# Moving the projection units between the slots of a state-space mixer, with the pairing of its decay tables one slot earlier

## The chip, the cores and the metric

The kernel runs on one core of a Trainium2 chip. The metric is the device time of one execution in microseconds. A core has five engines that run their own instruction streams and wait for each other by semaphores: TensorE (PE in the profile), VectorE (DVE), ScalarE (ACT), GpSimd (POOL) and SyncE (SP), which here issues nearly all DMA transfers.

## The reference

The program is two stacks of layers over one sequence of 512 tokens and width 1024. The change touches only the first layer, a state-space mixer with 32 heads in 8 groups that scans the sequence forwards and backwards in chunks of 128 tokens. Cut to what matters:

```python
z, xbc, dt = jnp.split(u @ w_in, [D_INNER, D_INNER + SSD_CONV_DIM], axis=-1)
xbc = jax.nn.silu(dwconv(xbc, conv_w, conv_b))          # 5 taps
xh, bm, cm = jnp.split(xbc, [D_INNER, D_INNER + SSD_GROUPS * SSD_STATE], axis=-1)
...
decay = jnp.exp(jnp.where(causal, cum[:, :, None] - cum[:, None], -jnp.inf))
y = einsum(cb[..., None] * decay, xdt) + einsum(cc, state) * jnp.exp(cum)
...
y = (y_forward + y_backward + xh * d_skip) * jax.nn.silu(z)
return rmsnorm(y per group, gnorm) @ w_out
```

## The kernel before, in words

**Units.** All large projections stream their weights through TensorE in *units*. A unit is 128x1024 weights in f32; ScalarE rounds it (`split_hi`, L137), VectorE takes the rest (`split_lo`, L147), and TensorE makes three products for each block (`mm3`, L79 to L81), 24 matmuls of 512 columns in a unit. A unit of the input projection gives one output tile (`stream`, 128x512); a unit of the output projection gives four tiles of six matmuls each. Tiles go round robin through three PSUM banks (`SB = 3`): tile t may start when tile t-3 has been read out (`bank_free`). Who reads a tile differs: a **z** tile is copied by ScalarE (L879); a **conv** tile is read by ScalarE for the centre tap (L866) and then by VectorE for four more taps (L992), and the last tap frees its bank; a tile of the **output** projection is added to `h` by VectorE (`close`, L960).

**Rounds and slots.** The mixer works in 10 rounds of 8 slots, and every engine's program is a walk over the same slots (i, k). In slot k TensorE first streams the unit planned for it and then does small matmuls. Round i streams the conv tiles of group i, while group g = i-1 is scanned and group f = i-2 is normalised and sent to the output projection. Before the change the order of units in a full round is: output half 1 of group i-3, conv 0, conv 1, z 1 of group i-1, output half 0 of group i-2, conv 2, conv 3, z 0 of group i (`SSD_AT`, `SSD_CONV`, `SSD_Z`).

**The decay tables.** For each group and chunk t, ScalarE cuts a table of both directions (`CUT`, L926, 8 instructions), GpSimd adds the two directions (the *join*, L712), and ScalarE takes the exponential (`DECAY`, L932). GpSimd also makes the masked products of the scanned group: two multiplications (L735) and an addition (L739) for chunk t in slot t+2, which VectorE multiplies with the decay table into `ssd_m` (L1070) in that slot. From that TensorE makes the output within the chunk (`y_intra`, L755), one slot later. VectorE also keeps the running state: a copy (L1079) in slot 3, then L1084 and L1087 in slots 4 and 5. TensorE's contributions to the state are L771, and the terms across chunks L786.

**Order in a slot.** VectorE in slot k: the conv tile of slot k-1, or the closing of the output tiles 1 to 3 of slot k-1; `split_lo` of the unit two ahead; closing of output tile 0; the residue of the normalised output (L1029, slot 3); `ssd_m`; the state; in slots 7 and 0 the assembly of a group's output (L974, L977). ScalarE: the conv or z tile of slot k-1, `split_hi`, the exponentials of `exp_cum` (L892), small work, cuts, decays. GpSimd: see `join_steps` below. All waits of an engine are in program order, so that what stands behind a waiting instruction waits too.

Of the kernel before, what the change touches and what calls it, by code (L numbers as in the profile page):

```python
# [15 lines left out]
ALU = mybir.AluOpType  # L16
# [276 lines left out]
def ssd_units(c, A):  # L293
# [8 lines left out]
    for i in range(NI):  # L302
        for k in range(NU):
# [4 lines left out]
            elif (i, k) in SSD_Z:  # L308
                g, p = SSD_Z[i, k]
                add_units(c, [kview(g * GW + p * P)], 1)  # L310
            elif k in SSD_CONV and i < SG:
                add_units(c, [kview((X0 + i * GW, X0 + i * GW + P, B0 + i * P, C0 + i * P)[SSD_CONV[k]])], 1)
            else:
                continue
# [5 lines left out]
def ssd_stage(nc, c, A, plan, gain):  # L320
# [8 lines left out]
    with ExitStack() as ctx:  # L329
# [273 lines left out]
        CONV = SSD_CONV  # L603
        CUT = {(0, 7): ((0, 0), (0, 1)), (1, 0): ((0, 2), (0, 3))}
        JOIN = {(1, 0): ((0, 0), (0, 1)), (1, 1): ((0, 2), (0, 3))}
        DECAY = {(1, 1): ((0, 0), (0, 1)), (1, 2): ((0, 2), (0, 3))}
        for g in range(1, SG):
            for t, cut, join, decay in ((0, (g, 3), (g, 4), (g, 5)), (1, (g, 4), (g, 5), (g, 6)),
                                        (2, (g, 5), (g, 6), (g + 1, 0)), (3, (g, 6), (g, 7), (g + 1, 1))):
                for table, slot in ((CUT, cut), (JOIN, join), (DECAY, decay)):  # L610
                    table[slot] = table.get(slot, ()) + ((g, t),)
# [80 lines left out]
        def _(pool):  # L692
# [15 lines left out]
            def join_steps(i, k):  # L708
                for pg, t in JOIN.get((i, k), ()):
                    pool.wait_ge(s_cut, 4 * pg + t + 1)  # L710
                    flat_steps = [steps[:, (4 * pg + t) % RING, d, :, :].rearrange("p h l -> p (h l)") for d in range(2)]
                    pool.tensor_tensor(flat_steps[0], flat_steps[0], flat_steps[1], ALU.add).then_inc(s_join, 1)  # L712

            for i, k in slots:
                g = i - 1
                if k == 0 and i - 2 in G:
                    complete(i - 2, 1)
                if g not in G:
# [21 lines left out]
                if k < 7:  # L740
                    join_steps(i, k)
# [2332 lines left out]
```

## Time and profile before

| | |
|---|---|
| time, median of 3 executions | 1795.95 us (1794.65 to 1796.39) |
| the profiled execution: its time, its span | 1796.39 us, 1794.7 us |
| TensorE busy over the span | 94% |
| this mixer's full rounds, counted from the first transpose | round 2: 59.4 us, rounds 3 to 7: 57.7 to 57.8 us each, from about 126 to 474 us |

The span runs from the first to the last instruction on the core; the time of an execution also holds what lies around it. Busy shares are means over many stages; a stage is read by its windows and by what each engine waits for. A row of the timeline gives the start, the duration, the engine and the line, what it writes and reads, how many like it were merged, and in brackets how long the engine was idle before it and what ended that.

### The profile page before, as it was taken

The page shows a single profiled execution, that of the slowest core. Times are in us where ns is not written, and L with a number is a line of the kernel's source. Part 1 is how long each engine was busy: PE and PEld are TensorE (multiplying, and loading weights), DVE is VectorE, ACT ScalarE, POOL GpSimd, SP SyncE. Part 2 cuts the span into 40 slices and gives each one's busy share as a digit, 9 for nine tenths or more (in the row PEclk, how much of TensorE's full clock was granted, in tenths as well). Part 3 has the DMA queues.
Part 4 walks back from the last instruction along what each step waited for, and adds up shares of the span by engine and source line. Part 5 has one row for each costly group of instructions (what it writes and reads, how often), then busy time and mean ns, then how long its engine had stood idle before and what let it go on. Part 6 is the DMA issues. An engine that isn't in the chain of part 4 may idle for free.

```text
span 1794.7 us, 20988 instructions
## 1 busy us (share of the span) xinstructions
PE 1691.4 (94%) x7944; PEld 1362.1 (76%) x7944; DVE 1132.1 (63%) x1520; ACT 842.1 (47%) x1365; POOL 372.8 (21%) x299
## 2 busy tenths in 40 slices
PE   6789999999969999999988899999899999999998
PEld 4677787777747778787866678887688688888886
DVE  5678877788767475756566767777556553434343
ACT  5666665666534354435344335456354442323232
POOL 0254554455541000000005212221220200000001
PEclk9899999999989999999998999999999999999999
DMA  3543444344212222222222323222233333333331
GB/s 105 170 139 120 129 118 129 128 134 126 77 34 82 59 71 71 75 78 71 59 72 63 82 59 83 64 72 89 82 90 99 94 92 97 94 94 102 97 94 71
DMA packets 260106, 164.58 MB, mean 92 GB/s; under 512 B 26909, under 2 KB 249286, under 8 KB 258982
## 3 DMA queue, kind: packets, MB, share of 16 engines
q1 hardware_dynamic: 260006, 163.25, 31.6%
q8 instruction: 63, 1.03, 0.2%
q14 instruction: 37, 0.30, 0.1%
HBM read 160.86 MB, written 2.36 MB: 91 GB/s over the span
## 4 chain that ended last, share of the span: by engine, by line
PE 76%; DVE 10%; ACT 6%; issue 3%; POOL 2%; DMA 2%; SPq 1%; ACTq 0%; DVEq 0%; POOLq 0%
PE stream L79 21%; PE stream L81 21%; PE stream L80 21%; DVE weights_lo L147 2%; ACT weights_hi L137 1%; PE q L786 1%; PE q L1974 1%; PE q L1998 1%; PE q L79 1%; PE q L81 1%; PE q L80 1%; PE q L813 1%; POOL h_sum_of_squares L220 1%; PE q L755 1%; PE q L771 1%
## 5 line engine op out<-in xcount | busy, mean ns | idle before, releaser
L79 PE MATMUL stream<-u_lo,weights_hi 128*128 128x512 f32 (+2 forms) x1312 | 534.0, 407 | 17.5 <-DVE h L960 6.0
L81 PE MATMUL stream<-u_hi,weights_hi 128*128 128x512 f32 (+2 forms) x1312 | 516.6, 394 | 0.0
L80 PE MATMUL stream<-u_hi,weights_lo 128*128 128x512 f32 (+2 forms) x1312 | 516.6, 394 | 0.0
L137 ACT ACTIVATE weights_hi<-weights_raw 128x1024 fp32r<-128x1024 f32 (+4 forms) x269 | 268.9, 1001 | 470.8 <-PE stream L81 442.8
L147 DVE TENSOR_TENSOR weights_lo<-weights_raw,weights_hi 128x1024 fp32r<-128x1024 f32 (+4 forms) x269 | 326.4, 1215 | 254.8 <-ACT weights_hi L137 254.4
L79 PEld LDWEIGHTS stream<-u_lo,weights_hi 128*128 128x128 f32 (+2 forms) x1312 | 248.7, 190 | 83.9 <-issue 16.3
L80 PEld LDWEIGHTS stream<-u_hi,weights_lo 128*128 128x128 f32 (+2 forms) x1312 | 248.9, 190 | 55.0 <-issue 5.1
L81 PEld LDWEIGHTS stream<-u_hi,weights_hi 128*128 128x128 f32 (+2 forms) x1312 | 248.2, 189 | 55.4 <-issue 0.7
L217 POOL COPY h_sum_of_squares<-h_squares 128x512 f32<-128x512 f32 x5 | 3.2, 649 | 798.9 <-ACT h_squares L205 798.9
L79 PE MATMUL stream<-mlp_a_lo,weights_hi 128*128 128x512 f32 x256 | 100.2, 391 | 0.0
L81 PE MATMUL stream<-mlp_a_hi,weights_hi 128*128 128x512 f32 x256 | 99.7, 389 | 0.0
L80 PE MATMUL stream<-mlp_a_hi,weights_lo 128*128 128x512 f32 x256 | 99.6, 389 | 0.0
L712 POOL TENSOR_TENSOR ssd_cum_steps<-ssd_cum_steps 128x512 f32<-128x512 f32 x32 | 54.4, 1699 | 153.6 <-ACT ssd_cum_steps L926 153.6
L735 POOL TENSOR_TENSOR ssd_work<-ssd_cb,ssd_dt_cols 128x512 f32<-128x512 f32 x64 | 75.3, 1198 | 37.1 <-DVE ssd_m L1070 31.5
L926 ACT ACTIVATE ssd_cum_steps<-ssd_cum_steps,ssd_cum_at_cols 128x128 f32<-128x128 f32 x256 | 77.9, 390 | 3.5 <-DMA ssd_cum_steps<-ssd_cum_rows 3.5
L2849 DVE SCALAR_TENSOR_TENSOR mlp_relu<-stream,h_squares 128x512 f32<-128x512 f32 x32 | 22.1, 691 | 70.2 <-PE stream L81 70.1
L1943 POOL TENSOR_TENSOR mix_conv<-mix_conv,att_tap_products 128x512 f32<-128x512 f32 x30 | 40.2, 1342 | 121.7 <-ACT att_tap_products L2057 119.7
L79 PE MATMUL stream<-ssd_y_lo,weights_hi 128*128 128x512 f32 x128 | 53.6, 419 | 11.4 <-DVE ssd_y_lo L1029 6.4
L220 POOL TENSOR_TENSOR h_sum_of_squares<-h_sum_of_squares,h_squares 128x512 f32<-128x512 f32 x34 | 48.8, 1435 | 72.2 <-ACT h_squares L205 70.4
L992 DVE SCALAR_TENSOR_TENSOR ssd_x<-stream,params,ssd_x 128x510 f32<-128x510 f32 (+1 forms) x64 | 47.8, 749 | 24.7 <-ACT ssd_x L866 23.0
L992 DVE SCALAR_TENSOR_TENSOR ssd_bc<-stream,params,ssd_bc 128x510 f32<-128x510 f32 (+1 forms) x64 | 47.9, 749 | 24.0 <-ACT ssd_bc L866 22.3
L2126 DVE SCALAR_TENSOR_TENSOR q<-mix_z,params,q 128x512 f32<-128x512 f32 x76 | 57.1, 751 | 1.7
(460 smaller groups left out, 2894.9 us busy)
## 6 DMA issues: line engine op xcount, KB each, us to landing
weights_raw<-in_w_mlp_dram SPq DMA_DIRECT2D x64, 512.0 KB, 3.9
weights_raw<-in_ssd_w_in_dram SPq DMA_DIRECT2D x48, 512.0 KB, 4.1
weights_raw<-in_gla_w_in_dram SPq DMA_DIRECT2D x40, 512.0 KB, 3.8
ssd_cum_steps<-ssd_cum_rows SPq DMA_DIRECT2D x32, 512.0 KB, 5.0
weights_raw<-in_w_in_dram SPq DMA_DIRECT2D x29, 512.0 KB, 3.8
ssd_exp_cum<-ssd_cum_pairs SPq DMA_DIRECT2D x16, 512.0 KB, 7.9
weights_raw<-in_ssd_w_out_dram SPq DMA_DIRECT2D x16, 512.0 KB, 3.6
weights_raw<-in_gla_w_out_dram SPq DMA_DIRECT2D x13, 512.0 KB, 3.4
```

The lines of the kernel that those rows point to most:

```text
L79: pe.matmul(out, lh, rl, start=first, stop=False, skip_group_check=skip)
L80: pe.matmul(out, ll, rh, start=False, stop=False, skip_group_check=skip)
L81: return pe.matmul(out, lh, rh, start=False, stop=last, skip_group_check=skip)
L137: act.activation(w_view(c, n)[0], raw_view(c, n), ACT.Copy).then_inc(c.w_rounded, 1)
L147: dve.tensor_tensor(lo, raw_view(c, n), hi.bitcast(F32), ALU.subtract).then_inc(c.w_split, 1)
L220: pool.tensor_tensor(acc[:, :], acc[:, :], c.sq[:, n % 2, :], ALU.add).then_inc(c.square_added, 1)
L712: pool.tensor_tensor(flat_steps[0], flat_steps[0], flat_steps[1], ALU.add).then_inc(s_join, 1)
L735: pool.tensor_tensor(ways[d].rearrange("p (h l) -> p h l", h=HPG), again(cbm[:, d, t * P:(t + 1) * P], HPG), spread(head(dtc, d, t, g), P) ...
L926: last = act.activation(steps[:, r, d, h, :], steps[:, r, d, h, :], ACT.Relu, scale=-1.0, bias=at_cols[:, t, col:col + 1])
L992: ins = dve.scalar_tensor_tensor(out=dst[:, a:b], in0=src[:, a + o:b + o], scalar=tap(tp, ct), in1=dst[:, a:b], op0=ALU.mult, op1=ALU.add)
L1943: pool.tensor_tensor(acc[:, LAST, :], acc[:, LAST, :], prod[:, e % 2, :], ALU.add)\
L2126: dve.scalar_tensor_tensor(out=dst, in0=src, scalar=par[:, w:w + 1], in1=q[4][:, :], op0=ALU.mult, op1=ALU.add).then_inc(s_tap, 1)
```

## The change

The units keep their number and size but stand in other slots. A full round becomes: z 0 and z 1 of group i-1 (slots 0 and 1), conv 0 and conv 1 (slots 2 and 3), output half 0 of group i-2 (slot 4), conv 2 and conv 3 (slots 5 and 6), output half 1 of group i-2 (slot 7). GpSimd joins a decay table in the slot in which ScalarE cuts it, at the front of its slot, where it was one slot later behind the masked products; the exponential follows one slot later. The exponentials of `exp_cum` move from slots 4 and 5 to slots 2 and 5.

```diff
-SSD_AT = {(g, half): (g + 2 + half, 4 - 4 * half) for g in range(SG) for half in range(2)}
-SSD_AT[SG - 1, 1] = (SG + 1, 7)
-SSD_CONV = {1: 0, 2: 1, 5: 2, 6: 3}
-SSD_Z = {(g, 7): (g, 0) for g in range(SG)}
-SSD_Z.update({(g + 1, 3): (g, 1) for g in range(SG)})
+SSD_AT = {(g, half): (g + 2, 4 + 3 * half) for g in range(SG) for half in range(2)}
+SSD_AT[SG - 2, 1] = (SG + 1, 0)
...
-            elif (i, k) in SSD_Z:
-                g, p = SSD_Z[i, k]
-                add_units(c, [kview(g * GW + p * P)], 1)
-            elif k in SSD_CONV and i < SG:
+            elif k in (0, 1) and 0 < i <= SG:
+                add_units(c, [kview((i - 1) * GW + k * P)], 1)
+            elif k in (2, 3, 5, 6) and i < SG:
...
-        CONV = SSD_CONV
+        CONV = {2: 0, 3: 1, 5: 2, 6: 3}
         CUT = {(0, 7): ((0, 0), (0, 1)), (1, 0): ((0, 2), (0, 3))}
-        JOIN = {(1, 0): ((0, 0), (0, 1)), (1, 1): ((0, 2), (0, 3))}
-        DECAY = {(1, 1): ((0, 0), (0, 1)), (1, 2): ((0, 2), (0, 3))}
+        DECAY = {(1, 0): ((0, 0), (0, 1)), (1, 1): ((0, 2), (0, 3))}
         for g in range(1, SG):
-            for t, cut, join, decay in ((0, (g, 3), (g, 4), (g, 5)), (1, (g, 4), (g, 5), (g, 6)),
-                                        (2, (g, 5), (g, 6), (g + 1, 0)), (3, (g, 6), (g, 7), (g + 1, 1))):
+            for t, cut, decay in ((0, (g, 3), (g, 4)), (1, (g, 4), (g, 5)), (2, (g, 5), (g, 6)),
+                                   (3, (g, 6), (g + 1, 0))):
...
             for i, k in slots:
                 g = i - 1
                 if k == 0 and i - 2 in G:
                     complete(i - 2, 1)
+                for pg, t in CUT.get((i, k), ()):
+                    pool.wait_ge(s_cut, 4 * pg + t + 1)
+                    flat_steps = ...
+                    pool.tensor_tensor(flat_steps[0], flat_steps[0], flat_steps[1], ALU.add).then_inc(s_join, 1)
                 if g not in G:
-                    join_steps(i, k)
                     continue
                 if k == 7:
-                    join_steps(i, k)
                     complete(g, 0)
...
-                if k < 7:
-                    join_steps(i, k)
...
-                if k in (4, 5) and g in G:
-                    p = k - 4
+                if k in (2, 5) and g in G:
+                    p = (k - 2) // 3
                     act.wait_ge(s_el, 32 * (g + 1))
```

## Rows read from the trace of the kernel before

**Rows 1.** The page: span, and each engine's busy time.
```profile
span 1794.7 us, 20988 instructions
PE 1691.4 (94%) x7944; PEld 1362.1 (76%) x7944; DVE 1132.1 (63%) x1520; ACT 842.1 (47%) x1365; POOL 372.8 (21%) x299
```

**Rows 2.** TensorE's waits from 16 to 545 us: total, times, longest.
```profile
PE stream L79 <- DVE h L960: 11.0, 8, 2.7
PE q L827 <- ACT ssd_bc L939: 7.7, 1, 7.7
...
PE q L827 <- DVE ssd_state_parts L977: 3.8, 1, 3.8
PE q L755 <- DVE ssd_m L1070: 3.0, 1, 3.0
...
PE q L771 <- DVE ssd_state L1079: 2.2, 1, 2.2
```

**Rows 3.** TensorE's timeline: the first transpose (slot 0) of three rounds.
```profile
125.78 0.46 PE L827 MATMUL q<-ident,ssd_x 128*128 128x128 f32 x2 [3.85 <-DVE ssd_state_parts L977]
...
185.20 0.30 PE L827 MATMUL q<-ident,ssd_x 128*128 128x128 f32 x1
...
242.95 0.30 PE L827 MATMUL q<-ident,ssd_x 128*128 128x128 f32 x1
```

**Rows 4.** TensorE's timeline, slots 2 to 5 of round 4.
```profile
257.86 1.02 PE L771 MATMUL q<-ssd_xw,ssd_b_tok 128*128 128x256 f32 x4
258.54 0.58 PE L79 MATMUL stream<-u_lo,weights_hi 128*128 128x512 f32 x1
...
264.22 1.02 PE L771 MATMUL q<-ssd_xw,ssd_b_tok 128*128 128x256 f32 x4
...
265.76 0.50 PE L79 MATMUL stream<-ssd_y_lo,weights_hi 128*128 128x512 f32 x1
...
273.95 0.47 PE L79 MATMUL stream<-u_lo,weights_hi 128*128 128x512 f32 x1 [1.00 <-DVE h L960]
```

**Rows 5.** ScalarE's timeline, slot 3 of round 4: the cut.
```profile
260.64 2.44 ACT L926 ACTIVATE ssd_cum_steps<-ssd_cum_steps,ssd_cum_at_cols 128x128 f32<-128x128 f32 x8
```

**Rows 6.** GpSimd's timeline, slots 3 to 6 of round 4.
```profile
257.97 2.04 POOL L735 TENSOR_TENSOR ssd_work<-ssd_cb,ssd_dt_cols 128x512 f32<-128x512 f32 x2 [4.18 <-DVE ssd_m L1070]
260.09 1.29 POOL L739 TENSOR_TENSOR ssd_work<-ssd_work 128x512 f32<-128x512 f32 x1
263.16 2.21 POOL L712 TENSOR_TENSOR ssd_cum_steps<-ssd_cum_steps 128x512 f32<-128x512 f32 x1 [1.77 <-ACT ssd_cum_steps L926]
266.06 3.02 POOL L735 TENSOR_TENSOR ssd_work<-ssd_cb,ssd_dt_cols 128x512 f32<-128x512 f32 x2 [0.69 <-DVE ssd_m L1070]
...
276.02 1.29 POOL L712 TENSOR_TENSOR ssd_cum_steps<-ssd_cum_steps 128x512 f32<-128x512 f32 x1 [3.82 <-ACT ssd_cum_steps L926]
```

**Rows 7.** VectorE's timeline, slots 2 to 4 of round 4.
```profile
257.15 0.68 DVE L1070 TENSOR_TENSOR ssd_m<-ssd_work,ssd_cum_steps 128x512 f32<-128x512 f32 x1
258.87 3.10 DVE L992 SCALAR_TENSOR_TENSOR ssd_x<-stream,params,ssd_x 128x510 f32<-128x510 f32 x4 [1.04 <-ACT ssd_x L866]
261.89 1.22 DVE L147 TENSOR_TENSOR weights_lo<-weights_raw,weights_hi 128x1024 fp32r<-128x1024 f32 x1
...
265.84 0.68 DVE L1079 COPY ssd_state<-q 128x512 f32<-128x512 f32 x1
```

**Rows 8.** Windows: us, busy us of PE, PEld, DVE, ACT, POOL, granted clock, DMA.
```profile
121.90:125.70 3.80, 0.03 (x1) 0.00 (x0) 1.68 (x3) 3.77 (x5) 2.29 (x3) 1.00 0.08 29
126.00:129.40 3.40, 3.40 (x18) 3.40 (x17) 1.32 (x1) 1.00 (x3) 3.18 (x3) 0.50 0.21 50
```

**Rows 9.** Line L656, the loads of exp_cum: issue to landing.
```profile
DMA to landing us min/median/max: 6.4/7.9/9.4
```

**Rows 10.** ScalarE's timeline: slot 7 of round 0, and round 8.
```profile
64.80 1.06 ACT L137 ACTIVATE weights_hi<-weights_raw 128x1024 fp32r<-128x1024 f32 x1 [1.46 <-DMA weights_raw<-in_ssd_w_in_dram]
...
497.28 2.00 ACT L892 ACTIVATE ssd_exp_cum<-ssd_exp_cum 128x1024 f32<-128x1024 f32 x2 [9.22 <-DMA ssd_exp_cum<-ssd_cum_pairs]
```

More of the change, by code:

```diff
@@ L307, in ssd_units @@
                 add_units(c, [v], 4)
-            elif (i, k) in SSD_Z:
-                g, p = SSD_Z[i, k]
-                add_units(c, [kview(g * GW + p * P)], 1)
-            elif k in SSD_CONV and i < SG:
-                add_units(c, [kview((X0 + i * GW, X0 + i * GW + P, B0 + i * P, C0 + i * P)[SSD_CONV[k]])], 1)
+            elif k in (0, 1) and 0 < i <= SG:
+                add_units(c, [kview((i - 1) * GW + k * P)], 1)
+            elif k in (2, 3, 5, 6) and i < SG:
+                add_units(c, [kview({2: X0 + i * GW, 3: X0 + i * GW + P, 5: B0 + i * P, 6: C0 + i * P}[k])], 1)
             else:
@@ L602, in ssd_stage @@
         G = range(SG)
-        CONV = SSD_CONV
+        CONV = {2: 0, 3: 1, 5: 2, 6: 3}
         CUT = {(0, 7): ((0, 0), (0, 1)), (1, 0): ((0, 2), (0, 3))}
-        JOIN = {(1, 0): ((0, 0), (0, 1)), (1, 1): ((0, 2), (0, 3))}
-        DECAY = {(1, 1): ((0, 0), (0, 1)), (1, 2): ((0, 2), (0, 3))}
+        DECAY = {(1, 0): ((0, 0), (0, 1)), (1, 1): ((0, 2), (0, 3))}
         for g in range(1, SG):
-            for t, cut, join, decay in ((0, (g, 3), (g, 4), (g, 5)), (1, (g, 4), (g, 5), (g, 6)),
-                                        (2, (g, 5), (g, 6), (g + 1, 0)), (3, (g, 6), (g, 7), (g + 1, 1))):
-                for table, slot in ((CUT, cut), (JOIN, join), (DECAY, decay)):
-                    table[slot] = table.get(slot, ()) + ((g, t),)
+            for t, cut, decay in ((0, (g, 3), (g, 4)), (1, (g, 4), (g, 5)), (2, (g, 5), (g, 6)),
+                                   (3, (g, 6), (g + 1, 0))):
+                CUT[cut] = CUT.get(cut, ()) + ((g, t),)
+                DECAY[decay] = DECAY.get(decay, ()) + ((g, t),)
         def conv_tile(g, j):
@@ L706, in complete @@
                 pool.tensor_tensor(y[:, p, :], y[:, p, :], zs[:, g % 2, p, :], ALU.mult).then_inc(s_fin, 1)
[L708 to L712, printed above, removed]
             for i, k in slots:
@@ L717, in _ @@
                     complete(i - 2, 1)
+                for pg, t in CUT.get((i, k), ()):
+                    pool.wait_ge(s_cut, 4 * pg + t + 1)
+                    flat_steps = [steps[:, (4 * pg + t) % RING, d, :, :].rearrange("p h l -> p (h l)") for d in range(2)]
+                    pool.tensor_tensor(flat_steps[0], flat_steps[0], flat_steps[1], ALU.add).then_inc(s_join, 1)
                 if g not in G:
-                    join_steps(i, k)
                     continue
                 if k == 7:
-                    join_steps(i, k)
                     complete(g, 0)
@@ L872, in _ @@
                     act.activation(flat(et), q[0][:, 0:NT * 64], ACT.Exp).then_inc(s_a, 1)
-                if (pi, pk) in SSD_Z:
+                if pk in (0, 1) and pi - 1 in G:
                     t = tile_of(pi, pk)
-                    zg, p = SSD_Z[pi, pk]
                     act.wait_ge(c.tile_done, t + 1)
-                    if zg >= 2:
-                        act.wait_ge(s_fin, 6 * (zg - 1))
-                    act.activation(zs[:, zg % 2, p, :], bank(c, t)[:, :], ACT.Copy)\
+                    if pi >= 3:
+                        act.wait_ge(s_fin, 6 * (pi - 2))
+                    act.activation(zs[:, (pi - 1) % 2, pk, :], bank(c, t)[:, :], ACT.Copy)\
                        .then_inc(c.bank_free[t % SB], 1)
@@ L940, in _ @@
                     if g in G:
-                        act.wait_ge(*free_value(c, tile_of(i, 3)))
+                        act.wait_ge(*free_value(c, tile_of(i, 1)))
                         act.activation(zs[:, g % 2, :, :], zs[:, g % 2, :, :], ACT.Silu).then_inc(s_zsilu, 1)
```

## The prediction, as written before the changed kernel had run

> **What bounds the kernel now.** I read the page first: TensorE is busy 94% of the span and no other engine is over 63% [rows 1], so the question in each stage is what TensorE waits for. Then I took its waits over the mixer that the change touches. From 16 to 545 us they are few [rows 2]: one wait for ScalarE's silu before the first scanned group (7.7), one before the second (3.8), eight for a closed output tile (11.0 in all), and a few at the end. Then I read the timeline by rounds. A full round takes 242.95 - 185.20 = 57.75 us [rows 3], and in such a round the only gap of TensorE is 1.00 us ahead of the unit of slot 5, which waits for the closing of output tile 1 [rows 4]. Rounds 2 to 7 all have this gap. So TensorE sets the pace, its own work is about 56.7 us a round, and the change neither adds nor removes a matmul. All it can win in these six rounds is 1.0 us each; what it can lose is any new wait. The rest of the reading is therefore: who frees the bank that each unit now needs, and when.
>
> **The banks in the new order.** A tile needs the bank of the tile three before it. Before, the output unit of slot 4 follows a z tile, which ScalarE reads at once. Now it follows conv 0 and conv 1: its second tile needs the bank of conv 0, and its third that of conv 1, freed by VectorE's last tap in slot 4. The second output unit, in slot 7, in the same way follows conv 2 and conv 3. I count time from the end of the stream of slot 2 (257.86 in rows 4, called 0 here).
>
> **When TensorE wants that bank.** Slot 3's stream begins at 258.54, ends at 264.22, and the output unit begins at 265.76: 7.90 [rows 4]. That order of work is the same after the change. Half a unit is half of 5.68, so the third tile is wanted at 7.90 + 2.84 = 10.7.
>
> **When VectorE frees it.** Conv 1's taps stand at the front of VectorE's slot 4, behind all of its slot 3, and slot 3 holds `ssd_m` for chunk 1 (L1070) and the state copy (L1079). `ssd_m` needs GpSimd's masked product for chunk 1. Before, GpSimd made it early, in its idle time. Now GpSimd must first do the join, and the join waits for ScalarE's cut of the same slot. The cut ends at 260.64 + 2.44 = 263.08, or 5.2 [rows 5]. ScalarE's work ahead of it in slot 3 is the same as before, only the conv tile's number differs. Then:
> - the join: 2.21 where it ran beside VectorE's L1029, as it will again, 1.29 alone [rows 6]. I take 2.2, as its surroundings are the first row's: to 7.5.
> - the masked product: 2.04 + 0.08 + 1.29 = 3.4 [rows 6], VectorE being idle then: to 10.9.
> - `ssd_m` 0.68 and the state copy 0.68, which overlap a little: to 12.2 [rows 7].
> - four taps, 3.10 [rows 7]: to 15.3. The release adds about 0.1: 15.4.
>
> The new wait of TensorE is 15.4 - 10.7 = 4.7 us. Bounds: with the join at 1.29 it is 3.8; with L735 at 3.02 as in its slower row [rows 6] it is 5.7.
>
> **What is late next.** `split_lo` (1.22, rows 7) and the closing of tile 0 come after the taps, so tile 3 would wait another 0.4. Slot 5's unit needs tile 1 closed; VectorE gets to it some 4.5 us after the taps, TensorE is still some 6 us away with the rest of the unit and its small matmuls. So today's 1.00 us goes. In slots 4 and 5 the same chain (cut, join, masked product, `ssd_m`) repeats. Chunk 2 has the cover of TensorE's own delay. Chunk 3 leaves VectorE about 3.3 us late at conv 2, whose bank nobody wants before slot 7, and about 1.2 us late at conv 3, which is wanted 5.4 us after its stream's end. There it just suffices: I reckon 0.7 us of small waits in slots 7 and 0, where the output unit of slot 0 has 0.5 now. That is +0.2; 0 at best, 2.5 if VectorE and GpSimd slow each other in slots 5 and 6.
>
> **The clock.** The granted clock was 1.00 through the 3.85 us gap before 125.78, and 0.50 (1.2 in place of 2.4 GHz) for the 3.4 us after it [rows 3, 8]. That round took 185.20 - 125.78 = 59.42 against 57.75: 1.67 us. The 1.00 us gaps cost nothing of this kind. The new gap is longer than 3.85, so I add 1.7 a round; it swallows the 0.4 of tile 3. Bounds: 0.4 if no clock is lost, 3.4 if the low clock lasts twice as long.
>
> The Trainium skill, "TensorE: Matmul & The Clock Gate", section "Why this matters for your kernels", tells one to leave no long gaps between bursts of matmuls, since TensorE goes back to its lower rate. That rule speaks against this change, and the trace agrees at 125.78; by it all six rounds pay, and if only every second one paid, the sum would be some 4 us lower.
>
> **A full round:** 4.7 + 1.7 + 0.2 - 1.0 = +5.6 us; times 6 (rounds 2 to 7): +33.6.
>
> **Costed at nothing.** The decay exponentials come a slot earlier and are ready well ahead of their use. SyncE's queue keeps its order: in a full round the conv units, the table loads and the output unit of slot 4 have the same place in the sequence as before, or stand one unit away. The exponential of `exp_cum` in slot 2 asks for a load that is issued only after VectorE's `split_lo` of slot 1 and needs 7.9 us, at most 9.4 [rows 9]. ScalarE will wait for it about 3 us, and behind it stand the norm's L910 and L913, for which VectorE's L1060 waits, and `ssd_m` of chunk 0. I reckon that VectorE is then 0.7 us late at conv 0. The idle time of VectorE behind the join covers it; without that cover it would cost 0.7.
>
> **The edges.** Round 0 has no unit in slot 7 now. ScalarE's 1.46 us wait for a load and its L137 of 1.06 [rows 10] leave the path to the silu for which TensorE waits 7.7 [rows 2]: -2.4 (0 to -2.5). Round 1 has no output unit. Its wait before L771 (2.2, rows 2) stays, longer by some 0.3; the wait before round 2's transposes (3.8) splits in two, since z 0 now comes after the last small matmuls rather than ahead of them: +1.2 in all (0 to +3). In round 8 nothing is cut, so no join holds GpSimd. The reload of `exp_cum`, for which ScalarE sat 9.22 us [rows 10], is issued two slots sooner, and the 3.0 us wait before L755 [rows 2] shrinks, but a wait for the norm of group 6 grows: -2 (-4 to +3). Edges together: -3.2.
>
> **Sum:** +33.6 - 3.2 = +30.4 on the profiled execution's 1796.39 (0.4 over the median, the highest of the three): 1827.
>
> **The rivals.**
> - *The clock stays up.* The gap comes but the clock is not lost: 1.3 less a round, 1819. For it: a 2.2 us gap cost nothing visible. Against: 3.85 us did.
> - *The lateness rolls on.* The chunk 3 chain makes VectorE late enough at conv 3 that the unit of slot 7 waits some 2.3 us too: +14, 1841. For it: my cover there is only about a tenth of a microsecond, and rows with both engines at work are slower. Against: TensorE's delay in slot 4 gives every other engine time.
> - *Faster.* The third output tile does not wait, because conv 1's bank is free by 10.7. Then only -1.0 + 0.2 a round and the edges stay: -4.8 - 3.2 = -8, 1788. It decides at the point where the chain from cut to last tap is 4.7 us shorter than I have it. Against: every link has a row, and each engine runs in order.
> - *No change.* A wait of about 1.5 us without clock loss, cancelled by the 1.0 gap that goes and the edges: 1796. It needs the chain 3 us shorter.
>
> **How the numbers follow.** Chances: forecast 0.58, clock stays 0.14, rolls on 0.20, faster 0.04, no change 0.04. The forecast's own bounds are 1827 - 13 (short join, 6 x 0.9, and no clock loss, 6 x 1.3) and + 16 (slower L735, 6 x 1.0, and the low clock twice as long in every round, 6 x 1.7). The range 1811 to 1845 takes in the first three cases and leaves the tails of the third and the last two out. A measurement of this kernel can tell about 0.2% (3.6 us) from no change. Slower by more than that: the first three cases, 0.92; faster 0.04; same 0.04.
>
> **What would show each step.** In rounds 2 to 7 of the changed kernel: a wait of TensorE before L79 of the output unit's third tile of some 4.7 us, ended by VectorE's L992; the join L712 starting right behind the cut L926, with L735 behind it and VectorE idle before L1070 in slot 3; the 1.00 us wait for L960 gone; a granted clock of 0.50 after each long gap; rounds of 63.3 us. The prediction is wrong if the third tile does not wait, if the clock holds, or if TensorE also waits over 1 us in slot 7.

## The result

The changed kernel takes 1843.74 us (median of four executions, 1839.36 to 1845.85) against 1795.41 us of the kernel before in the same comparison: a ratio of 1.0266 [1.0245, 1.0287]. The prediction said 1827 with a range of 1811 to 1845, so the time is slower as forecast and inside the range, but only 1.3 us below its upper end; two of the four executions lie above it. The profiled execution is the lowest of the four, 1839.36 us; everything below is read from it, span against span: 1837.6 - 1794.7 = +42.9 us, where the prediction had +30.4. Of the medians' difference, 48.3 us, some 5 us are therefore not in this account.

The page of the changed kernel, span and busy time of each engine, answers to [rows 1]:

```profile
span 1837.6 us, 20988 instructions
PE 1703.0 (93%) x7944; PEld 1368.1 (74%) x7944; DVE 1107.7 (60%) x1520; ACT 842.0 (46%) x1365; POOL 362.3 (20%) x299
```

The instruction counts are the same. TensorE is busy for 11.6 us more although it executes the same matmuls, and idle for about 31 us more. Its waits from 16 to 600 us (total, times, longest), which answer to [rows 2], say for what:

```profile
PE stream L79 <- DVE ssd_x L980: 33.2, 6, 5.6
PE stream L79 <- DVE ssd_y_lo L1017: 6.8, 3, 5.2
PE q L744 <- DVE ssd_m L1058: 5.7, 2, 4.6
PE q L760 <- DVE ssd_state L1067: 5.3, 1, 5.3
PE stream L79 <- DVE h L948: 5.0, 2, 2.7
PE q L816 <- ACT ssd_bc L927: 4.8, 1, 4.8
PE q L775 <- DVE ssd_state_parts L965: 4.3, 2, 3.6
```

The first row is the new wait: six times about 5.5 us, once in each of rounds 2 to 7, before a matmul that streams into a bank which the last conv tap (now L980) frees. The closed output tile of slot 5, for which the kernel before waited in every round, is gone from rounds 2 to 7. The fourth row and all but 0.7 us of the last belong to round 1. The second, third and fifth belong to the rounds from 8 on, but for 0.5 us of the second. The sixth is the silu at the start, 4.8 where it was 7.7.

**Where the time went.** The first transposes of the rounds, and one TensorE gap with the work of the other engines ahead of it, from the changed kernel's timeline (start, duration, engine, line, what is written and read, how many, and in brackets the idle time ahead and what ended it). These rows answer to [rows 3 to 7]:

```profile
70.08 0.47 PE L816 MATMUL q<-ident,ssd_x 128*128 128x128 f32 x1 [4.79 <-ACT ssd_bc L927]
129.23 0.30 PE L816 MATMUL q<-ident,ssd_x 128*128 128x128 f32 x1 [0.50 <-DVE ssd_state_parts L965]
193.86 0.30 PE L816 MATMUL q<-ident,ssd_x 128*128 128x128 f32 x1
518.10 0.30 PE L816 MATMUL q<-ident,ssd_x 128*128 128x128 f32 x1
...
273.90 1.02 PE L760 MATMUL q<-ssd_xw,ssd_b_tok 128*128 128x256 f32 x4
276.68 2.44 ACT L914 ACTIVATE ssd_cum_steps<-ssd_cum_steps,ssd_cum_at_cols 128x128 f32<-128x128 f32 x8
279.08 1.22 DVE L1017 TENSOR_TENSOR ssd_y_lo<-ssd_y,ssd_y_hi 128x1024 fp32r<-128x1024 f32 x1
279.19 2.23 POOL L710 TENSOR_TENSOR ssd_cum_steps<-ssd_cum_steps 128x512 f32<-128x512 f32 x1 [12.64 <-ACT ssd_cum_steps L914]
281.39 2.03 POOL L726 TENSOR_TENSOR ssd_work<-ssd_cb,ssd_dt_cols 128x512 f32<-128x512 f32 x2
281.80 0.50 PE L79 MATMUL stream<-ssd_y_lo,weights_hi 128*128 128x512 f32 x1
283.50 1.29 POOL L730 TENSOR_TENSOR ssd_work<-ssd_work 128x512 f32<-128x512 f32 x1
284.75 1.26 POOL L710 TENSOR_TENSOR ssd_cum_steps<-ssd_cum_steps 128x512 f32<-128x512 f32 x1
284.83 1.74 DVE L1058 TENSOR_TENSOR ssd_m<-ssd_work,ssd_cum_steps 128x512 f32<-128x512 f32 x1 [4.53 <-POOL ssd_work L730]
286.49 0.68 DVE L1067 COPY ssd_state<-q 128x512 f32<-128x512 f32 x1
287.09 3.09 DVE L980 SCALAR_TENSOR_TENSOR ssd_x<-stream,params,ssd_x 128x510 f32<-128x510 f32 x4
290.23 0.79 PE L79 MATMUL stream<-ssd_y_lo,weights_hi 128*128 128x512 f32 x1 [5.42 <-DVE ssd_x L980]
```

Read the chain from the bottom. TensorE starts the third output tile at 290.23, right behind the taps of conv 1. VectorE could begin these at 287.09 because `ssd_m` stood before them, and ahead of `ssd_m` it sat idle for 4.53 us until GpSimd's masked product was there. GpSimd itself had been idle for 12.64 us, since its first instruction of slot 3 was the join, and the join waits for the cut of the same slot (276.68 + 2.44 = 279.12).

The windows of the changed kernel (start:end, length, busy time of PE, PEld, DVE, ACT and POOL, granted clock, DMA share, GB/s): round 4, the stretch behind its gap, rounds 2 to 7 together, and round 1.

```profile
258.99:323.60 64.61, 59.19 (x285) 46.70 (x285) 41.80 (x60) 35.90 (x65) 27.34 (x23) 0.95 0.38 114
290.30:294.90 4.60, 4.60 (x11) 3.63 (x12) 4.57 (x8) 0.00 (x0) 0.00 (x0) 0.50 0.52 153
129.23:518.10 388.87, 355.11 (x1704) 280.02 (x1705) 254.43 (x360) 214.95 (x390) 165.42 (x133) 0.95 0.38 111
70.08:129.23 59.15, 49.73 (x232) 40.02 (x233) 37.26 (x48) 39.85 (x81) 27.56 (x22) 0.89 0.43 125
```

The same windows of the kernel before (round 4, rounds 2 to 7, round 1):

```profile
242.95:300.70 57.75, 56.74 (x285) 45.09 (x285) 45.62 (x61) 35.97 (x65) 29.16 (x23) 1.00 0.43 128
125.78:473.94 348.16, 342.01 (x1704) 272.22 (x1705) 272.60 (x358) 214.62 (x389) 175.36 (x133) 1.00 0.42 124
73.90:125.78 51.88, 45.83 (x233) 37.67 (x233) 38.12 (x48) 39.43 (x80) 27.56 (x22) 0.96 0.40 124
```

A round is now 64.61 us for 57.75: TensorE's idle time in it rose from 1.01 to 5.42, and its busy time from 56.74 to 59.19. The second part is the clock: the granted clock is 0.50 (1.2 of 2.4 GHz) for the 4.6 us behind the gap. Over the whole span the 42.9 us are:

| stretch | before | after | difference | forecast |
|---|---|---|---|---|
| to the first transpose | 73.90 | 70.08 | -3.8 | -2.4 |
| round 1 | 51.88 | 59.15 | +7.3 | +1.2 |
| rounds 2 to 7 | 348.16 | 388.87 | +40.7 | +33.6 |
| round 8 on, to the last unit of the normalised output | 64.82 | 66.64 | +1.8 | -2 |
| the rest | 1255.91 | 1252.88 | -3.0 | 0 |

The last stretch holds nothing of the change. In the thirteen profiles of this study it lies between 1252.8 and 1255.9 us with no order in it, so its 3.0 is taken for scatter.

### The profile page after: what moved, and what is told of

It reads as the page before. It is cut to its first block, busy times and chain, and to the rows that moved or that the text cites. A ratio compares the mean times of both kernels' runs of the same rounds, so it can differ in the third digit from the quotient of the medians.

```text
span 1837.6 us, 20988 instructions
## 1 busy us (share of the span) xinstructions
PE 1703.0 (93%) x7944; PEld 1368.1 (74%) x7944; DVE 1107.7 (60%) x1520; ACT 842.0 (46%) x1365; POOL 362.3 (20%) x299
## 4 chain that ended last, share of the span: by engine, by line
PE 65%; DVE 12%; issue 9%; ACT 6%; POOL 5%; DMA 2%; SPq 1%; ACTq 0%; POOLq 0%; DVEq 0%
PE stream L79 18%; PE stream L81 18%; PE stream L80 18%; ACT weights_hi L137 2%; DVE weights_lo L147 2%; POOL ssd_work L726 2%; PE q L775 1%; DVE ssd_x L980 1%; PE q L1962 1%; PE q L1986 1%; DMA ssd_exp_cum<-ssd_cum_pairs 1%; POOL ssd_work L730 1%; PE q L79 1%; PE q L81 1%; PE q L80 1%
## 5 line engine op out<-in xcount | busy, mean ns | idle before, releaser
L79 PE MATMUL stream<-ssd_y_lo,weights_hi 128*128 128x512 f32 x128 | 61.0, 477 | 45.2 <-DVE ssd_x L980 33.2
L710 POOL TENSOR_TENSOR ssd_cum_steps<-ssd_cum_steps 128x512 f32<-128x512 f32 x32 | 45.3, 1416 | 232.4 <-ACT ssd_cum_steps L914 232.4
L1058 DVE TENSOR_TENSOR ssd_m<-ssd_work,ssd_cum_steps 128x512 f32<-128x512 f32 x32 | 31.2, 975 | 68.8 <-POOL ssd_work L730 68.8
L79 PEld LDWEIGHTS stream<-ssd_y_lo,weights_hi 128*128 128x128 f32 x128 | 28.4, 222 | 58.5 <-DVE ssd_x L980 35.7
```

What stands on the lines that cost most here:

```text
L79: pe.matmul(out, lh, rl, start=first, stop=False, skip_group_check=skip)
L1058: dve.tensor_tensor(mm[:, t % 2, :, :].rearrange("p h l -> p (h l)"), work[:, t % 2, :], steps[:, (4 * g + t) % RING, 0, :, :].rearrange(" ...
```

## The experiments

The theory from the trace: the price is made by GpSimd's join standing first in its slot and waiting for a cut of that slot; the new places of the units only decide which of TensorE's banks is late; and the clock adds a fixed price for each gap. The first rival: the new places by themselves (an output unit behind two conv tiles) are the fault. The second: the exponentials of `exp_cum`, moved ahead of the data they need. All ratios are to the kernel before, timed on the same chip.

| kernel | units | join | exponentials in slots | us | ratio [95%] |
|---|---|---|---|---|---|
| new slots only | new | late | 4, 5 | 1793.88 | 0.9999 [0.9990, 1.0009] |
| old GpSimd | new | late | 2, 5 | 1810.59 | 1.0094 [1.0079, 1.0109] |
| products first | new | same slot, last | 2, 5 | 1819.71 | 1.0140 [1.0125, 1.0155] |
| join first, old slots | old | same slot, first | 4, 5 | 1822.72 | 1.0157 [1.0142, 1.0172] |
| old exponentials | new | same slot, first | 4, 5 | 1833.01 | 1.0222 [1.0207, 1.0238] |
| the change | new | same slot, first | 2, 5 | 1843.74 | 1.0266 [1.0245, 1.0287] |

### The products ahead of the join

On the changed kernel. The join stays in the slot of its cut, but behind the masked products, in rounds that scan a group.

```diff
+            def join_steps(i, k):
                 for pg, t in CUT.get((i, k), ()):
                     pool.wait_ge(s_cut, 4 * pg + t + 1)
...
                 if k == 7:
+                    join_steps(i, k)
                     complete(g, 0)
...
+                if k < 7:
+                    join_steps(i, k)
```

> The changed kernel, with one thing undone: within a slot GpSimd makes the masked products first and joins the table behind them (the join stays in the slot of its cut). Theory 'join first' (the join holds GpSimd until the cut is done, and with it the masked product of chunk 1, ssd_m and conv 1's taps): the wait of TensorE for L980 in the output unit falls from 5.5 us to 1 us or less in rounds 2 to 7, the clock stays up, rounds of about 58 us instead of 64.8, time 1788 to 1800. Rival 'unit order' (a conv tile right ahead of the output unit is late by itself, the join only adds): 2 to 3 us of the wait stay, time 1808 or more. Rival 'exponentials' (ScalarE's wait for exp_cum in slot 2 is what makes the slot late): no change, 1840.

Measured: 1819.71 us, 24 us off the changed kernel, but short of the expected recovery. Rounds 2 to 7 take 369.73 us (before: 348.16). TensorE's waits from 130 to 470 us:

```profile
PE stream L79 <- DVE ssd_x L986: 12.2, 6, 2.0
PE stream L79 <- DVE h L954: 7.3, 9, 0.9
PE stream L79 <- DVE ssd_y_lo L1023: 3.6, 5, 1.1
```

The long gap has shrunk from 5.5 to 2.0 us, so half of the loss was the order within GpSimd's slot. Of the wait for the taps 2.0 us stay, and 1819.71 lies where the rival "unit order" had put it: by this kernel alone that rival still stands. The next two kernels decide it.

### GpSimd as before

On the changed kernel. The tables of join and decay and `join_steps` are those of the kernel before (join one slot later, exponential of the decay two). What is left of the change is the new slots and the moved exponentials.

```diff
+        JOIN = {(1, 0): ((0, 0), (0, 1)), (1, 1): ((0, 2), (0, 3))}
+        DECAY = {(1, 1): ((0, 0), (0, 1)), (1, 2): ((0, 2), (0, 3))}
...
+            for t, cut, join, decay in ((0, (g, 3), (g, 4), (g, 5)), (1, (g, 4), (g, 5), (g, 6)),
+                                        (2, (g, 5), (g, 6), (g + 1, 0)), (3, (g, 6), (g, 7), (g + 1, 1))):
+                for table, slot in ((CUT, cut), (JOIN, join), (DECAY, decay)):
```

> The changed kernel with all of GpSimd's old timing: products first, the join one slot behind its cut, the exponential two slots behind. Only the new slots of the units and the exponentials of exp_cum in slots 2 and 5 are left. Theory 'join first': the same as with the join behind the products in the same slot, within 3 us, 1788 to 1800. Rival 'unit order': 1808 or more in both. If it is faster than e1 by more than 3 us, the join in the same slot costs something of its own even behind the products.

Measured: 1810.59 us; rounds 2 to 7 take 362.31 us. TensorE's waits from 130 to 470 us:

```profile
PE stream L79 <- DVE ssd_x L987: 7.1, 6, 1.2
PE stream L79 <- DVE h L955: 7.0, 6, 1.2
PE stream L79 <- DVE ssd_y_lo L1024: 6.9, 6, 1.5
```

and ScalarE's exponential of slot 2 in the timeline of that kernel:

```profile
320.79 1.06 ACT L887 ACTIVATE ssd_exp_cum<-ssd_exp_cum 128x1024 f32<-128x1024 f32 x1 [3.69 <-DMA ssd_exp_cum<-ssd_cum_pairs]
```

Two things follow. Against the kernel with the products first it is 9.1 us faster: the join in the slot of its cut, with the decay's exponential behind it, costs that much even behind the products, where at most 3 us had been expected. Of the 7.4 us in rounds 2 to 7, 4.3 are busy time of TensorE, as the granted clock falls in two of the six rounds there and in none here. And with the join late there is still a loss of 16 us against the kernel before, which again is in the range of the rival "unit order". It stands in three small waits a round (1.2 us each on average), all for VectorE. ScalarE sits 3.69 us for a load ahead of the exponential of slot 2.

### Only the new slots

The kernel above with the exponentials back in slots 4 and 5. Against the kernel before, this has nothing but the new places of the units.

```diff
-                if k in (2, 5) and g in G:
-                    p = (k - 2) // 3
+                if k in (4, 5) and g in G:
+                    p = k - 4
```

> As e2 (all of GpSimd's old timing, new slots of the units), and the exponentials of exp_cum back in slots 4 and 5 too: of the change only the new slots of the units are left. In e2 TensorE waits 0.9 to 1.5 us a round for ssd_y_lo ahead of the output unit. Theory 'the cover is gone' (with the join no longer idling VectorE, the wait for the load in slot 2 reaches TensorE): that wait goes, 6 x 1.1, and the time is about 1804. Rival 'slots alone' (the wait for ssd_y_lo comes from the new place of conv 0, ahead of it on VectorE): 1810 as in e2.

Measured: 1793.88 us in ten executions, ratio 0.9999 [0.9990, 1.0009]; rounds 2 to 7 take 346.71 us. TensorE's waits from 130 to 470 us are one of 0.8 us a round, where the kernel before had 1.0:

```profile
PE stream L79 <- DVE ssd_x L987: 4.9, 6, 0.8
```

The new places by themselves cost nothing over the whole kernel, so the first rival falls. (They are not free everywhere: round 1 takes 55.23 us here, 3.3 more than before, and an earlier start and the rounds behind it give that back.) And what lies between this kernel and the last, the places of the exponentials, costs 1810.59 - 1793.88 = 16.7 us, 15.6 of them in rounds 2 to 7. That is more than the expected 6.6 us: not only the wait for `ssd_y_lo` went but also that for the closing, and the one for the taps fell from 1.2 to 0.8 us. The prediction had costed it at nothing.

### The old exponentials under the changed kernel

The same two lines on the changed kernel, join first.

> The changed kernel with the exponentials of exp_cum back in slots 4 and 5. In the changed kernel ScalarE waits 2 to 3 us in slot 2 for their load. Theory 'covered' (VectorE idles 3 to 4 us behind the join in slot 3, so that lateness of slot 2 is made up there): 1838 to 1846, no change against the changed kernel. Rival 'not covered': 1 us a round and more off, 1834 or less.

Measured: 1833.01 us, ratio 1.0222 [1.0207, 1.0238], whose interval does not touch the changed kernel's [1.0245, 1.0287]. Not the "no change" that was expected. Rounds 2 to 7 take 381.65 us, 1.2 less a round. TensorE's waits from 130 to 470 us:

```profile
PE stream L79 <- DVE ssd_x L980: 21.8, 5, 4.4
```

The gap is 4.4 in place of 5.5 us. The timeline of this kernel around `ssd_m` of chunk 1 shows why:

```profile
346.46 0.69 DVE L1058 TENSOR_TENSOR ssd_m<-ssd_work,ssd_cum_steps 128x512 f32<-128x512 f32 x1 [4.53 <-POOL ssd_work L730]
347.18 1.26 POOL L710 TENSOR_TENSOR ssd_cum_steps<-ssd_cum_steps 128x512 f32<-128x512 f32 x1 [0.76 <-DVE ssd_m L1058]
```

`ssd_m` takes 0.69 us here and 1.74 in the changed kernel. In the changed kernel GpSimd's join of chunk 1 begins at 284.75, 0.08 us before `ssd_m` (284.83), and `ssd_m` ends only 0.56 us after that join does (286.01). Here the exponential in slot 4 holds ScalarE's cut of chunk 1 back, the join comes behind `ssd_m`, and nothing overlaps.

### The join of chunk 1 made to wait for `ssd_m`

On the changed kernel, GpSimd in slot 4 waits for `ssd_m` of chunk 1 before it joins. The exponentials stay where the change put them. This takes the overlap away and nothing else.

```diff
                 for pg, t in CUT.get((i, k), ()):
+                    if k == 4 and g in G:
+                        pool.wait_ge(s_m, 4 * g + 2)
                     pool.wait_ge(s_cut, 4 * pg + t + 1)
```

> The changed kernel, with one wait more: GpSimd's join of chunk 1 (slot 4) waits until VectorE's ssd_m of chunk 1 is done. In the changed kernel that join starts 0.1 us before ssd_m, which then takes 1.74 us instead of 0.69; with the exponentials back in slots 4 and 5 (e5) ScalarE's cut is 1 us later, the join too, and ssd_m takes 0.69. Theory 'contention' (this overlap is what e5 saved): ssd_m 0.69 again, TensorE's wait for L980 4.4 us instead of 5.5, rounds of 63.6 us, about 1835. Rival 'late slot 2' (the wait of ScalarE for the load in slot 2 is what e5 saved): the time stays at 1843.

Measured: 1838.10 us, ratio 1.0244 [1.0230, 1.0258]. The gap (first fence, TensorE's waits from 130 to 470 us) and the two instructions (second fence, timeline):

```profile
PE stream L79 <- DVE ssd_x L982: 22.9, 5, 4.6
PE stream L79 <- DVE ssd_y_lo L1019: 1.0, 2, 0.5
```

```profile
349.75 0.69 DVE L1060 TENSOR_TENSOR ssd_m<-ssd_work,ssd_cum_steps 128x512 f32<-128x512 f32 x1 [3.30 <-POOL ssd_work L732]
350.53 1.26 POOL L712 TENSOR_TENSOR ssd_cum_steps<-ssd_cum_steps 128x512 f32<-128x512 f32 x1 [0.81 <-DVE ssd_m L1060]
```

The overlap explains 0.9 us of the gap (5.5 to 4.6) and 384.30 against 388.87 us in rounds 2 to 7. The whole time moved in the expected direction, but its interval overlaps the changed kernel's: the saving is shown in the trace and not by the times. Between this kernel and the one with the old exponentials 384.30 - 381.65 = 2.7 us are left in these rounds, nearly all of it idle time of TensorE (its busy time is 355.6 and 355.5): the gap is 0.2 us longer each time, and the two waits for `ssd_y_lo` (1.0 us), which the kernel with the old exponentials does not have, point to the late slot 2 of the rival. No run separates these.

### The join first in the old slots

On the kernel before: only the join moves to the front of the slot of its cut, and the decay with it. This is the other half of "which part alone".

```diff
-        JOIN = {(1, 0): ((0, 0), (0, 1)), (1, 1): ((0, 2), (0, 3))}
-        DECAY = {(1, 1): ((0, 0), (0, 1)), (1, 2): ((0, 2), (0, 3))}
+        DECAY = {(1, 0): ((0, 0), (0, 1)), (1, 1): ((0, 2), (0, 3))}
...
+                for pg, t in CUT.get((i, k), ()):
+                    pool.wait_ge(s_cut, 4 * pg + t + 1)
+                    ...
-                if k < 7:
-                    join_steps(i, k)
```

> The kernel before, with its old slots of the units, but the join at the front of the slot of its cut, as in the changed kernel, and the exponential one slot behind. Theory 'both are needed' (the chain from the cut is late by some 5 us, but it only costs that where a bank hangs on it; in the old order the output unit's third tile needs a z tile's bank): VectorE is late, output tile 3 waits some 2 us for the closing of tile 0, the 1.0 us wait in slot 5 goes: +1 us a round, time about 1802 (1796 to 1812). Rival 'the join alone' (late masked products cost the same whatever the order of the units): 1830 to 1845.

Measured: 1822.72 us, ratio 1.0157 [1.0142, 1.0172]: about 20 us more than was expected. Rounds 2 to 7 take 372.63 us. Its longest gap in the timeline of round 4, and a window just behind that gap:

```profile
285.02 0.50 PE L79 MATMUL stream<-ssd_y_lo,weights_hi 128*128 128x512 f32 x1 [2.21 <-DVE h L953]
```

```profile
285.90:289.30 3.40, 3.40 (x12) 2.27 (x12) 1.62 (x4) 1.96 (x3) 1.63 (x2) 0.50 0.83 300
```

The two waits, 2.21 and 0.75 us in each of rounds 3 to 7 (2.19 and 2.35 in round 2), replace the 1.0 of before. The time lies between what the theory had (1802) and what its rival had (1830 or more). The expectation had left out that the clock could fall behind such gaps. It fell in every round, 0.50 for 3.4 us: in rounds 3 to 7 right behind the gap of 2.2 us, and in round 2 only behind the second one. The join first is thus bad in either order of the units. The new places add to it, though they cost nothing without it: they turn its lateness from a wait of 3.0 us a round into one of 4.4 with the exponentials where they were (1822.72 to 1833.01 us), and of 5.5 in the changed kernel.

### TensorE kept at work in the gap

On the changed kernel. TensorE does 20 more matmuls of 128x512 ahead of the third output tile in rounds 2 to 7, into a bank of the small matmuls that nobody reads then. This is added work whose result is thrown away.

```diff
         t = c.tiles_before[n] + j
+        if fill and j == 2:
+            fill(hi[:, 0, 0:P], xh(0))
...
+            def fill_gap(w, x):
+                for _ in range(20):
+                    pe.matmul(q[4][:, :], w, x, start=True, stop=True)
```

> The changed kernel with 20 matmuls of 512 columns more (4.5 us at full clock, their result is not used) between the second and the third tile of the output unit of slot 4, in rounds 2 to 7: work added where TensorE waits. Theory 'the clock is part of the price': the granted clock stays at 1.00 in these rounds, the wait falls to about 1 us, rounds of 62.5 us instead of 64.8, some 13 us faster than the changed kernel, 1830. Rival 'only the wait costs': nothing gained, 1843 or a little more.

Measured: 1830.54 us, ratio 1.0200 [1.0182, 1.0217]. With more work the kernel is 13 us faster than the changed one. The window of its round 4:

```profile
256.03:319.08 63.05, 61.86 (x305) 48.76 (x305) 42.73 (x60) 35.87 (x65) 27.60 (x23) 1.00 0.40 118
```

The granted clock is 1.00 throughout, and the gap left is 1.1 us. Rounds 2 to 7 take 378.57 us: 1.7 less a round than the changed kernel. That is the price of the clock, by time, with the wait for VectorE left as it was.

### The small gap of the old slots filled

On the kernel with the join first in the old slots: 8 such matmuls between the third and the fourth output tile (condition `j == 3`, range of 8). It asks whether the 2.2 us gap pays for the clock.

```diff
+        if fill and j == 3:
+            fill(hi[:, 0, 0:P], xh(0))
...
+                for _ in range(8):
+                    pe.matmul(q[4][:, :], w, x, start=True, stop=True)
```

> As e3 (old slots, join first), with 8 matmuls of 512 columns (1.8 us at full clock, result not used) between tile 2 and tile 3 of the output unit in rounds 2 to 7. In e3 TensorE's gap there is only 2.2 us, and yet the granted clock is 0.50 for 3.4 us after each. Theory 'a 2.2 us gap costs the clock': the clock stays up in these rounds, the wait falls to 0.4 us, rounds of 59.9 us instead of 61.6, about 1812. Rival: the clock falls for another reason or its price is nothing: 1822 as in e3.

Measured: 1825.77 us, ratio 1.0167 [1.0152, 1.0183]; it did not become faster. The wait had not been removed but moved by one unit, to the first tile of slot 5 (timeline):

```profile
284.23 0.50 PE L79 MATMUL stream<-ssd_y_lo,weights_hi 128*128 128x512 f32 x1 [0.41 <-DVE h L960]
289.69 0.47 PE L79 MATMUL stream<-u_lo,weights_hi 128*128 128x512 f32 x1 [2.35 <-DVE h L960]
```

But by luck it answers a like question. A gap of 2.33 to 2.35 us stands in each of the six rounds; behind it the granted clock stayed at 1.00 in rounds 2 and 3 and fell in rounds 4 to 7. Windows of round 3 (clock kept) and round 4 (clock lost):

```profile
193.18:254.82 61.64, 58.86 (x292) 46.54 (x293) 42.08 (x61) 35.95 (x65) 28.84 (x23) 1.00 0.41 120
254.82:318.08 63.26, 60.47 (x292) 47.67 (x293) 42.06 (x61) 35.96 (x65) 29.75 (x23) 0.97 0.40 117
```

The same program and the same wait, and 63.26 - 61.64 = 1.6 us between them, all of it in TensorE's busy time. It is the second measure of the clock's price.

### The taps ahead of the wait

On the changed kernel. VectorE's `ssd_m` of chunk 1 and the state copy move from slot 3 behind the taps of slot 4, so that the taps which free the bank no longer stand behind GpSimd.

```diff
+                if g in G:
+                    if k == 2:
+                        masked(0)
+                    if k == 4:
+                        masked(1)
+                        keep_state(0)
+                    if k in (4, 5):
+                        masked(k - 2)
+                        keep_state(k - 3)
```

> The changed kernel, join still first, but VectorE does ssd_m of chunk 1 and the state copy in slot 4, behind conv 1's taps, split_lo and the closing of tile 0, instead of in slot 3 ahead of them. This takes the waiting instruction from in front of the taps and leaves everything else late. Theory (only what stands ahead of the taps on VectorE costs the 5.5 us): the wait for L980 falls to about 1 us; the closings of slot 5 become late instead, some 2 us in front of slot 5's unit; time 1812 to 1825. Rival (GpSimd's lateness reaches TensorE by whatever way): 1835 to 1845.

Measured: 1838.34 us, ratio 1.0254 [1.0238, 1.0270]. The expected gain did not come. TensorE's waits from 130 to 470 us:

```profile
PE stream L79 <- DVE h L948: 20.0, 10, 3.7
PE stream L79 <- DVE ssd_y_lo L1017: 4.4, 5, 1.5
```

The wait for the taps is gone, and one for the closing of the output tiles stands at the next unit, 3.7 us in every round. `ssd_m` still waits for GpSimd, only later in VectorE's program, and now the closings wait behind it. GpSimd's lateness reaches TensorE by whichever bank VectorE frees next.

### The gap of the kernel before, removed

On the kernel before. The prediction read the 1.00 us wait of slot 5 [rows 4] as the closing of output tile 1 coming too late. Here that tile is closed at the end of VectorE's slot 4, behind `ssd_m`, and not in slot 5.

```diff
-                    for j in range(1, 4):
+                    for j in range(2 if pk == 4 and pi < SG else 1, 4):
                         close(pi, pk, j)
...
+                if k == 4 and i < SG and (i, k) in SSD_OUT:
+                    close(i, k, 1)
```

> The kernel before, with one thing moved: in rounds 2 to 7 VectorE closes output tile 1 in slot 4, right behind ssd_m of chunk 2, and no longer behind the state update in slot 5. The 1.00 us wait of TensorE for it, once a round, should go: 6 us off, 1788 to 1790. Rival: TensorE finds another wait (tile 2's closing for the unit of slot 6, or the state) and the time stays within 2 us of 1794.

Measured: 1787.56 us, ratio 0.9967 [0.9957, 0.9977], faster than both kernels. Round 4 and rounds 2 to 7 in its windows:

```profile
241.02:297.73 56.71, 56.69 (x284) 45.15 (x285) 45.03 (x61) 35.97 (x65) 29.17 (x23) 1.00 0.43 131
125.93:467.86 341.93, 341.76 (x1704) 272.45 (x1705) 269.07 (x358) 214.61 (x389) 174.79 (x133) 1.00 0.43 126
```

TensorE is busy for 56.69 of 56.71 us. So the whole of what a new order could win in rounds 2 to 7 was 348.16 - 341.93 = 6.2 us, as [rows 3, 4] had said.

A last kernel adds to this the one early gain of the change, a shorter start: z 0 of group 0 moves from round 0, slot 7 to round 1, slot 0.

```diff
+SSD_Z[1, 0] = SSD_Z.pop((0, 7))
```

> As e7 (the kernel before, output tile 1 closed in slot 4), and the unit z 0 of group 0 moved from slot 7 of round 0 to slot 0 of round 1, as the change has it; nothing else of the change. In all kernels with the new slots the first transpose comes 2.8 to 4 us earlier. Theory: this is ScalarE's wait for a load and one split_hi off the path, and the gain is kept: 3 us faster than e7, about 1784.5. Rival: round 1 gives it back, since z 1 and the splits behind it come later: 1787 to 1788.

Measured: 1787.14 us, ratio 0.9954 [0.9942, 0.9967]. The first transpose comes at 69.86 in place of 73.54 us, but the time is not told apart from 1787.56: inconclusive.

## Why the prediction was right, and where its sizes were off

**The place and the chain were right.** With 0 at the end of the stream of slot 2 (273.90 in the changed kernel):

| event | predicted | measured |
|---|---|---|
| cut done | 5.2 | 5.2 |
| join done | 7.5 | 7.5 |
| masked product done | 10.9 | 10.9 |
| third tile wanted | 10.7 | 10.9 |
| `ssd_m` done | 11.6 | 12.7 |
| state copy done | 12.2 | 13.3 |
| last tap, bank free | 15.4 | 16.3 |
| wait of TensorE | 4.7 | 5.4 |

**The term that was too small by the overlap.** Of `ssd_m` the prediction took 0.68 us from a row in which GpSimd was idle. It took 1.74. The kernel with the join behind `ssd_m` put the cause in that pair: 0.69 and a gap of 4.6, against the predicted 4.7. The prediction had priced overlaps for the join (2.2, right) and, in its bound, for the products, and not for VectorE's own instruction. The price stood in the trace of the kernel before, in the very slot that it was reading: its row of 0.68 (257.15) is that of chunk 0, and the row of chunk 1 in the same round, which begins inside the join of 263.16 [rows 6], is this:

```profile
264.16 1.76 DVE L1070 TENSOR_TENSOR ssd_m<-ssd_work,ssd_cum_steps 128x512 f32<-128x512 f32 x1
```

Over its 32 instructions the median of `ssd_m` in the kernel before is 1.36 us, and 0.68 is its fastest form.

Two pairs of rows of the changed kernel show the form of it: the join at 279.19 began inside VectorE's L1017, ended at 281.42, 1.12 us after that one had ended, and took 2.23; `ssd_m` began inside the join of chunk 1 and ended 0.56 us after it. Whoever comes second seems to begin when the first is through. The Trainium skill, "SBUF — State Buffer", section "SBUF: two separate sides", says that GpSimd and a VectorE operation with two SBUF inputs take their shared ports for a whole instruction, the first of them blocking the other; the trace agrees in both directions.

**The clock.** Forecast +1.7 a round, with the 0.4 of tile 3 in it. Round 4 has TensorE's busy time up by 59.19 - 56.74 = 2.45 and no idle time beside the one gap. The clock was low for 4.6 us of work in it, where the model in [rows 8] had 3.4; it had begun to fall while TensorE still waited (0.80 on average from 284.80 to 290.20). By time saved with the gap filled it is 1.7 a round, and by two rounds of one kernel 1.6. So the mechanism and its order were right, and the rival "the clock stays up" is out. One argument that was given for this rival, that a gap of 2.2 us cost nothing visible, does not hold in general: in the old slots with the join first the clock fell in every round.

**The old gap** of 1.00 us went as forecast, and slots 7 and 0 have no waits at all in round 4, where the prediction had reckoned +0.2. The rival "the lateness rolls on" did not come about: apart from 0.47 us in slot 4 of round 3, the six long gaps are TensorE's only waits of note in rounds 2 to 7. Its number, 1841, is nearer to the measured 1843.74 than the forecast's 1827 is, so the time alone would have spoken for the wrong story. So round 4 is 4.41 + 2.45 = +6.9 us; rounds 3 to 7 are 7.1 each, against 5.6. Round 2 is +5.2, since it had paid for the clock before the change already ([rows 8]: 59.42 for 57.75), which the six-fold sum had not taken off.

**"Costed at nothing" failed.** The prediction knew the mechanism: the exponential of `exp_cum` waits for its load in slot 2 (about 3 us reckoned, 2.23 and 3.69 measured in two kernels), behind it the norm is late, then VectorE. It said that VectorE's idle time behind the join covers it, at a price of 0.7 us a round without the cover. Where the join is late and there is no such cover, the price is 15.6 / 6 = 2.6 us a round. And even with the cover the old exponentials won 1.2 us a round in rounds 2 to 7. Taking only the overlap away won 0.8 of that: without an exponential in slot 4 ScalarE's cut of chunk 1 comes earlier, so that its join meets `ssd_m`. That path was not in the prediction. The other 0.4 a round is idle time of TensorE whose cause stays open; the ratios of the two kernels, 1.0244 and 1.0222, have intervals that overlap.

**The edges** were forecast as -3.2 and were +5.3 over the mixer's stretches (+2.3 with the scatter of the rest). The start won more than forecast (3.8). Round 1 was the miss: +7.3 for +1.2, outside its bounds of 0 to 3. Its wait before L760, which had been reckoned at 2.2 + 0.3, was 5.28, the 3.8 us wait became 3.63 + 0.50, and the granted clock fell from 0.96 to 0.89, so that TensorE's busy time rose by 49.73 - 45.83 = 3.9. Ahead of the 5.28 stands the chain of the full rounds once more: join at 89.87, masked product until 95.48, `ssd_m` at 95.51 beside the next join (1.74 again), state copy at 97.18. The prediction had followed that chain in rounds 2 to 7 and not in round 1, where TensorE needs the state copy itself. Not all of the 7.3 is the join's, since with the new slots alone round 1 already took 3.3 more than before. In round 8, where no join is left, both waits of the forecast moved as it said, but not by its sizes. The 3.0 us wait before L755 for the last chunk shrank to 1.1 (L744 now). The wait for the norm grew: the exponential of slot 2 waited 2.97 us for its load, VectorE's L1048 sat idle for 7.70 us until the norm was there, and TensorE waited 4.6 us before L744 for the first chunk. So the stretch lost 1.8 us where -2 was forecast, inside its bounds. With the exponentials back in slots 4 and 5 these two waits are 3.0 and 1.8 us and the stretch is no shorter (66.97 us against 66.64).

In the sum: the gap +0.8, the clock +0.7 and the small waits -0.2 make 1.2 to 1.5 a round more than forecast, 7.1 over the six rounds, and the edges 8.5, less the 3.0 of the rest: 12.5 more than 30.4.

**What was luck.** That the time still fell inside the range is in part luck. The upper end, 1845, had been set by slower products of GpSimd and by the low clock lasting twice as long, and by the rival "rolls on". The products were not slower and nothing rolled on. What filled that room instead was the clock, within its bound, a slow `ssd_m` that had no bound, and round 1, which was 4.3 us beyond its own.

## What to carry to other kernels

Before an instruction is put first in its engine's slot, ask what it waits for in that same slot, and follow the wait through the engines that run in order behind it to the next bank or buffer that must come free; moving the victim within its engine does not help while the late producer stays. Read the most that a reordering can win from the idle time of the engine that sets the pace (6.2 us here), and set it against every new wait, each with the clock's price on top. And test an edit with several parts one part at a time: here the new slots alone were free, the join first cost 28 to 39 us, and a line that looked harmless 11 to 17. Last, take a duration from the row of the same instruction in the same slot, with the same neighbours at work, and not from a like one nearby.

## What the runs showed of the hardware

- In the old slots with the join first, gaps of TensorE of 2.2 us were followed by a granted clock of 0.50 for 3.4 us in five rounds of six, while the 1.00 us gaps of the kernel before had 1.00 throughout. In another kernel gaps of 2.35 us cost the clock in four rounds of six, and in a third gaps of 2.0 us in two of six. With the gaps of 5.5 us it fell each time. The price was 1.6 to 2.5 us a round where it was measured.
- Twenty useless matmuls a round, in a stretch in which TensorE would have waited, made the kernel 13 us faster.
- `ssd_m` (two inputs in SBUF, 128x512 f32) takes 0.69 us alone and 1.74 when GpSimd's join began 0.08 us ahead of it; the join takes 1.26 us alone and 2.23 when VectorE's L1017 was first.
